# Half-row norm statistics, residual updates and turns, and a first norm gain spread by TensorE

### What is the reference?

```python
def rmsnorm(x, g):
    y = x * lax.rsqrt(jnp.mean(x * x, axis=-1, keepdims=True) + EPS)
    return y * g

mem_n = rmsnorm(mem, mem_norm_g)
for i in range(2):
    u = rmsnorm(x, mix_pre_g[i])
    h = mamba2_mixer(u, ...) if i == 0 else moba_attention(...) @ moba_w_o[0]
    x = x + rmsnorm(h, mix_post_g[i])
    u = rmsnorm(x, mem_pre_g[i])
    x = x + rmsnorm(memory_cross_attention(u, mem_n, w_q, w_kv, w_o), mem_post_g[i])
    u = rmsnorm(x, ffn_pre_g[i])
    x = x + rmsnorm((silu(gate) * up) @ w_down, ffn_post_g[i])
```

### Which lines change?

- `m_part` multiplies its last two units in four quarters, one for each token tile and half row, and signals each quarter.
- At the six boundaries the square sums, the product with the gain, the addition to x, the norm and its transposes are made in half rows of 512. The product with the gain comes ahead of the inverse root, which is applied in the operation that adds to x.
- At the inner boundaries the first token tile's hi and lo are taken between the second tile's update and its norm, and VectorE's and ScalarE's work on the third weight unit ahead moves behind both tiles' norms. The fills are given out in half units: one ahead of the first tile's transposes, two ahead of the second's, one behind. At the boundary after `wo1` the table of the silu is loaded ahead of the last turn.
- The output is stored in four halves instead of two tiles.
- The first norm's gain is read as one row of 4 KB, first in the queue, and TensorE spreads it over the partitions by a product with a row of ones; `warm` is 3, then 4, then 4 rounds of 4 matmuls instead of 10 and 6. GpSimd instead of VectorE copies one parameter row.

```diff
...
-WARM = [10, 6]
+WARM = [3, 4, 4]
...
+        def sums_in(c, half):
+            return c + 1 if c < 4 else 2 * (c - 4) + 5 + half
...
+            sp.dma_start(first_row[0:1, :], TURN_GAIN[0].unsqueeze(0)).then_inc(row_loaded, 16)
             for t in range(ST):
                 sp.dma_start(x[:, t, :], A["x"][0, t * P:(t + 1) * P, :]).then_inc(x_loaded[t], 16)
-            sp.dma_start(pre_row[:], every_row(TURN_GAIN[0])).then_inc(pre_first, 16)
...
-                sp.wait_ge(x_ready, 2 * len(POST_GAIN) - 1 + t)
-                sp.dma_start(out[0, t * P:(t + 1) * P, :], x[:, t, :]).then_inc(stored, 16)
-            sp.wait_ge(stored, 16 * ST)
+                for half in range(2):
+                    sp.wait_ge(x_ready, 4 * (len(POST_GAIN) - 1) + 2 * t + half + 1)
+                    cols = slice(half * 512, half * 512 + 512)
+                    sp.dma_start(out[0, t * P:(t + 1) * P, cols], x[:, t, cols]).then_inc(stored, 16)
+            sp.wait_ge(stored, 16 * 2 * ST)
...
+            pool.wait_ge(par_loaded, 64)
+            d_rows = slice(D_ROW, D_ROW + XT)
+            pool.tensor_copy(par_rows[d_rows, 1, :].rearrange("c (e n) -> c e n", e=2), d_pair[d_rows, :].unsqueeze(2).broadcast_to([XT, 2, HD])).then_inc(consts_made, 1)
+            pool.wait_ge(u_ready, 4)
...
-                steps = [(i, t) for i in range(n - 2) for t in range(ST)] + [(i, t) for t in range(ST) for i in (n - 2, n - 1)]
-                for i, t in steps:
-                    u = U[(name, i)]
-                    if t == 0:
-                        ready(i)
-                        pe.wait_ge(w_lo_done, u + 1)
-                    elif i == 0 and last_y:
-                        last_y()
-                    for r in range(MR):
-                        k = i * MR + r
-                        ah, al = act_hi[:, k, t * P:(t + 1) * P], act_lo[:, k, t * P:(t + 1) * P]
-                        for half in range(2):
-                            cols = slice(r * D + half * 512, r * D + half * 512 + 512)
-                            wh, wl = hi[:, u % SLOTS, cols], lo[:, u % SLOTS, cols]
-                            ins = product(bank[:, 4 + 2 * t + half, :], [(ah, wh), (ah, wl), (al, wh)],
-                                          k == 0, k == n * MR - 1)
-                    if t == ST - 1:
-                        ins.then_inc(w_used, 1)
-                    elif i == n - 1:
-                        ins.then_inc(m_half, 1)
+                def part(i, t, half, r):
+                    u, k = U[(name, i)], i * MR + r
+                    ah, al = act_hi[:, k, t * P:(t + 1) * P], act_lo[:, k, t * P:(t + 1) * P]
+                    cols = slice(r * D + half * 512, r * D + half * 512 + 512)
+                    wh, wl = hi[:, u % SLOTS, cols], lo[:, u % SLOTS, cols]
+                    return product(bank[:, 4 + 2 * t + half, :], [(ah, wh), (ah, wl), (al, wh)], k == 0, k == n * MR - 1)
+                for i in range(n - 2):
+                    ready(i)
+                    pe.wait_ge(w_lo_done, U[(name, i)] + 1)
+                    for t in range(ST):
+                        if t and i == 0 and last_y:
+                            last_y()
+                        for r in range(MR):
+                            for half in range(2):
+                                ins = part(i, t, half, r)
+                    ins.then_inc(w_used, 1)
+                for t in range(ST):
+                    for half in range(2):
+                        for i in (n - 2, n - 1):
+                            if t == 0 and half == 0:
+                                ready(i)
+                                pe.wait_ge(w_lo_done, U[(name, i)] + 1)
+                            for r in range(MR):
+                                ins = part(i, t, half, r)
+                            if t and half:
+                                ins.then_inc(w_used, 1)
+                        if not (t and half):
+                            ins.then_inc(m_quarter, 1)
 
             def turn(k, name=None, i=0):
 
 
-                if name:
-                    fill(name, i)
                 for t in range(ST):
-                    if name and t:
-                        fill_half(name, i + 1, 0)
-                    pe.wait_ge(u_ready, 2 * k + t + 1)
+                    if name:
+                        if t:
+                            fill_half(name, i, 1)
+                        fill_half(name, i + t, 0)
                     for half in range(2):
+                        pe.wait_ge(u_ready, 4 * k + 2 * t + half + 1)
...
             warm(WARM[0])
+            pe.wait_ge(row_loaded, 16)
+            for half in range(2):
+                product(bank[:, half, :], [(ones_row[0:1, :], first_row[0:1, half * 512:(half + 1) * 512])], True, True).then_inc(pre_first, 1)
+            warm(WARM[1])
             pe.wait_ge(ident_loaded, 16)
             turn(0)
 
@@ -571,7 +597,7 @@
             for r in range(2):
                 ins = pe.transpose(bank[:, 3, r * P:(r + 1) * P], par_rows[:, r, :], ident)
             ins.then_inc(par_turned, 1)
-            warm(WARM[1])
+            warm(WARM[2])
...
+            def statistic_halves(c, t, src, first, second):
+                for half, (s, count) in enumerate((first, second)):
+                    cols = slice(half * 512, half * 512 + 512)
+                    act.wait_ge(s, count)
+                    act.activation(ntmp[:, t, cols], src[:, cols], ACT.Square,
+                                   accum_out=stats[:, 0 if half else 6, c:c + 1]).then_inc(sum_ready, 1)
+                    act.wait_ge(sum_ready, sums_in(c, half))
+                    if half == 0:
+                        own.mark(act.activation(stats[:, 7, c:c + 1], stats[:, 6, c:c + 1], ACT.Identity, bias=eps_col, scale=1.0 / D))
+                own.wait()
+                own.mark(act.activation(stats[:, 1, c:c + 1], stats[:, 0, c:c + 1], ACT.Ln, bias=stats[:, 7, c:c + 1], scale=1.0 / D))
+                own.wait()
+                act.activation(stats[:, 2, c:c + 1], stats[:, 1, c:c + 1], ACT.Exp, scale=-0.5).then_inc(stat_ready, 1)
...
-                act.wait_ge(m_half, n + 1)
-                statistic(stat_col(n, 0, 0), 0, msum[0])
-                hi_upto(last + 2)
+                statistic_halves(stat_col(n, 0, 0), 0, msum[0], (m_quarter, 3 * n + 1), (m_quarter, 3 * n + 2))
+                if units_ahead(n) > last + 2:
+                    hi_upto(last + 2)
                 if POST_TURN[n] is not None:
-                    act.wait_ge(x_ready, 2 * n + 1)
-                    statistic(stat_col(n, 0, 1), 0, x[:, 0, :])
-                act.wait_ge(w_used, last + 1)
-                statistic(stat_col(n, 1, 0), 1, msum[1])
-                hi_upto(units_ahead(n))
+                    statistic_halves(stat_col(n, 0, 1), 0, x[:, 0, :], (x_ready, 4 * n + 1), (x_ready, 4 * n + 2))
+                statistic_halves(stat_col(n, 1, 0), 1, msum[1], (m_quarter, 3 * n + 3), (w_used, last + 1))
                 if POST_TURN[n] is not None:
-                    act.wait_ge(x_ready, 2 * n + 2)
-                    statistic(stat_col(n, 1, 1), 1, x[:, 1, :])
+                    turn(POST_TURN[n], actT_hi, [0])
+                    statistic_halves(stat_col(n, 1, 1), 1, x[:, 1, :], (x_ready, 4 * n + 3), (x_ready, 4 * n + 4))
+                if units_ahead(n) > last + 2:
+                    hi_upto(units_ahead(n))
...
+            act.preload_act_table_set("silu_and_others")
+            turn(7, actT_hi, [1])
...
+            def inverse_rms(c, gains=None):
+                total, _, r, v, step, result, total0, _, v0 = [stats[:, n, c:c + 1] for n in range(9)]
+                dve.wait_ge(sum_ready, sums_in(c, 0))
+                if c < 4:
+                    own.mark(dve.tensor_scalar(v, total, -0.5 / D, -0.5 * EPS, ALU.mult, ALU.add))
+                else:
+                    own.mark(dve.tensor_scalar(v0, total0, -0.5 / D, -0.5 * EPS, ALU.mult, ALU.add))
+                    if gains:
+                        gains(0)
+                    dve.wait_ge(sum_ready, sums_in(c, 1))
+                    own.wait()
+                    own.mark(dve.tensor_scalar(v, total, -0.5 / D, v0, ALU.mult, ALU.add))
+                    if gains:
+                        gains(1)
...
-                    dve.wait_ge(*((pre_loaded, 16 * k) if k else (pre_first, 16)))
-                dve.scalar_tensor_tensor(out=ntmp[:, t, :], in0=src[:, t, :], scalar=stats[:, 5, c:c + 1],
-                                         in1=pre_row[:], op0=ALU.mult, op1=ALU.mult).then_inc(u_ready, 1)
-            def turn(k, dst_hi, dst_lo):
-                for t in range(ST):
+                    dve.wait_ge(*((pre_loaded, 16 * k) if k else (pre_first, 2)))
+                for half in range(2):
+                    cols = slice(half * 512, half * 512 + 512)
+                    dve.scalar_tensor_tensor(out=ntmp[:, t, cols], in0=src[:, t, cols], scalar=stats[:, 5, c:c + 1],
```

(81 more changed lines are left out.)

### Where does the old version spend its time?

How to read it: one execution, slowest core, us unless ns; L and a number is a source line. 1 busy time by engine, 2 the same in 40 slices (tenths; PEclk the granted TensorE clock), 3 DMA queues, 4 the chain that set the end, 5 groups by cost and what they waited for, 6 DMA issues and landing times.

```text
span 957.9 us, 15627 instructions
## 1 busy us (share of the span) xinstructions
PE 925.8 (97%) x6624; PEld 858.1 (90%) x6624; DVE 568.7 (59%) x645; ACT 482.9 (50%) x654; POOL 55.2 (6%) x67
## 2 busy tenths in 40 slices
PE   8999999999999989999999999999999599999996
PEld 7999998878898889999988999987998499999885
DVE  6788466895755655554543854665844745554533
ACT  6566467763645554444434644666544544444332
POOL 1000003450000000000000220000000000000000
PEclk9999999999999999999999999999999799999999
DMA  8856444235642565555555796424652355555551
GB/s 264 267 189 190 144 148 138 90 91 193 207 169 88 180 204 187 175 175 178 191 202 176 238 271 207 132 100 132 222 172 91 110 167 184 175 175 178 201 192 44
DMA packets 121061, 163.80 MB, mean 171 GB/s; under 512 B 4076, under 2 KB 106916, under 8 KB 121012
## 3 DMA queue, kind: packets, MB, share of 16 engines
q1 hardware_dynamic: 117684, 151.99, 49.0%
q0 software_dynamic: 3328, 11.10, 3.8%
HBM read 162.01 MB, written 1.07 MB: 170 GB/s over the span
## 4 chain that ended last, share of the span: by engine, by line
PE 83%; DVE 10%; ACT 4%; issue 2%; DMA 1%; SPq 0%; DVEq 0%; POOL 0%; ACTq 0%; POOLq 0%
PE bank L449 75%; DVE w_lo L1148 2%; DVE ntmp L1211 1%; PE bank L756 1%; PE bank L727 1%; DVE x L1214 1%; DVE ntmp L1190 1%; ACT ntmp L867 1%; PE bank L645 1%; PE bank L551 1%; DMA d_pair<-in_ssm_d_dram 1%; DVE stats L1179 1%; DVE stats L1181 1%; PE bank L811 1%; DMA pre_row<-in_kv_norm_g_dram 1%
## 5 line engine op out<-in xcount | busy, mean ns | idle before, releaser
L1148 DVE TENSOR_TENSOR w_lo<-w_raw,w_hi 128x2048 fp32r<-128x2048 f32 x135 | 309.1, 2294 | 215.2 <-ACT w_hi L845 215.1
L449 PE MATMUL bank<-actT_hi,w_hi 128*128 128x256 f32 x1280 | 365.5, 286 | 3.6 <-DVE actT_lo L1198 1.6
L449 PE MATMUL bank<-actT_lo,w_hi 128*128 128x256 f32 x1280 | 363.8, 284 | 0.0
L449 PE MATMUL bank<-actT_hi,w_lo 128*128 128x256 f32 x1280 | 363.7, 284 | 0.0
L845 ACT ACTIVATE w_hi<-w_raw 128x2048 fp32r<-128x2048 f32 x135 | 256.7, 1907 | 94.7 <-DMA w_raw<-in_ffn_w_down_dram 52.8
L449 PEld LDWEIGHTS bank<-actT_hi,w_hi 128*128 128x128 f32 x1280 | 246.9, 193 | 5.8 <-issue 5.0
L449 PEld LDWEIGHTS bank<-actT_lo,w_hi 128*128 128x128 f32 x1280 | 246.9, 193 | 0.1
L449 PEld LDWEIGHTS bank<-actT_hi,w_lo 128*128 128x128 f32 x1280 | 246.9, 193 | 0.0
L449 PE MATMUL bank<-w_hi,hT_hi 128*128 128x512 f32 x176 | 68.6, 390 | 0.0
L449 PE MATMUL bank<-w_lo,hT_hi 128*128 128x512 f32 x176 | 68.6, 390 | 0.0
L449 PE MATMUL bank<-w_hi,hT_lo 128*128 128x512 f32 x176 | 68.5, 389 | 0.0
(11 more groups left out here) (209 smaller groups left out, 1293.1 us busy)
## 6 DMA issues: line engine op xcount, KB each, us to landing
w_raw<-in_ffn_w_gu_dram SPq DMA_DIRECT2D x44, 1024.0 KB, 5.1
w_raw<-in_ffn_w_down_dram SPq DMA_DIRECT2D x22, 1024.0 KB, 4.9
w_raw<-in_ssm_w_in_dram SPq DMA_DIRECT2D x20, 1024.0 KB, 5.4
w_raw<-in_mem_w_kv_dram SPq DMA_DIRECT2D x16, 1024.0 KB, 5.5
w_raw<-in_ssm_w_out_dram SPq DMA_DIRECT2D x8, 1024.0 KB, 5.0
w_raw<-in_mem_w_q_dram SPq DMA_DIRECT2D x8, 1024.0 KB, 5.4
w_raw<-in_mem_w_o_dram SPq DMA_DIRECT2D x8, 1024.0 KB, 5.0
w_raw<-in_w_kv_dram SPq DMA_DIRECT2D x8, 1024.0 KB, 5.6
```

Of the source, the lines that this page charges most:

```text
L449: ins = pe.matmul(dst, a, b, start=first and n == 0, stop=last and n == len(passes) - 1, skip_group_check=True)
L1148: dve.tensor_tensor(lo[:, s, :], raw[:, s, :], hi[:, s, :].bitcast(F32), ALU.subtract).then_inc(w_lo_done, 1)
```

### How fast was the old version?

| what | us |
|---|---|
| median of 3 runs | 960.06 (960.03 to 960.82) |
| the profiled execution | 959.71, its span in the trace 957.9 |
| TensorE matmuls busy | 925.8 (97% of the span) |
| VectorE busy | 568.7 (59%) |
| ScalarE busy | 482.9 (50%) |
| GpSimd busy | 55.2 (6%) |
| granted TensorE clock, mean | 0.989 |

### What happened to the run time?

The kernel needs nearly the same time, 0.19% less.

| | us |
|---|---|
| before, median | 960.05 (20 executions, 958.76 to 961.29) |
| changed, median | 958.37 (20 executions, 955.61 to 961.28) |
| ratio | 0.9981, 95% interval 0.9974 to 0.9988 |
| profiled execution of the changed kernel | 955.78, its span 954.0 |

The kernel is 1.7 us (0.2%) faster, where 10 us were forecast. Its executions lie in three groups, near 955.8, 958.4 and 960 us; the profiled one belongs to the shortest, so its trace shows 4 us of gain, more than the median has.

What follows compares the result with a forecast made beforehand. TensorE was taken to bound the kernel, the change acting on its waits at the start, boundaries and end. Terms 1.7 + 4 + 4.4 + 0.7 = 10.8 us, taken as 10, gave 950.0 us, range 946.5 to 953.5.

Steps and rivals of the forecast that it cites:

- 1.7 at the end: Behind the last product: halves take 0.5 us of squares and 1.3 of gain product off the chain; 1.7 us.
- 4 at the boundary after `wo1`: Boundary without fills, TensorE idle 10.4 us: savings of 1.8, 0.5, 0.7 and 1.0, together 4 us.
- 4.4 at the four boundaries with fills: Each idles 1.33 us; earlier second-tile rows and weight splits behind the norms save about 1.1 each, 4.4 us.
- The step on the start: Kernel start: halved norm and parameter copy off VectorE's path save 0.7 us, perhaps eaten by the clock.
- squares and gain product: Boundary without fills: the end's two savings, first half's squares and gain product under the last quarter of matmuls; 1.8 us.
- half of the last norm: Boundary without fills: transposes run under the norm's second half; 0.7 us.
- the 0.5 us for squares of the new x under its addition: Boundary without fills: squares of the new x run under the addition's second half; 0.5 us.
- the 1.0 us for a second tile that no longer queues behind the first on ScalarE: Boundary without fills: second tile no longer waits behind the first's full-row squares on ScalarE; 1.0 us.

Runs made afterwards that it cites:

- the second measurement: The changed kernel, untouched, profiled again: 959.36 us, ratio 0.999 (0.9978 to 1.0001) to the kernel before.

### Why was the prediction wrong: the boundaries paid, the addresses and the start took it back?

The forecast was 10 us: 1.7 at the end, 4 at the boundary after `wo1`, 4.4 at the four boundaries with fills, 0.7 at the start, 10.8 in sum. Measured were 1.7 us (958.37 for 960.05, ratio 0.9981). Of the missing 9 us, some 4.5 went to the addresses, 2.3 to the boundary after `wo1`, 0.5 to the boundaries with fills, and the start, forecast as a gain, gave nothing or took up to 0.9 us.

**The main cause: the change moves most of the activations in memory, and 816 matmuls become 5 ns slower.** The sum had no term for it. The half sums need three more rows in the statistics tile (`[P, 6, 32]` to `[P, 9, 32]`), which is placed ahead of y, hT and oT; all of them move by 384 bytes in each partition. The 128x512 matmuls with a stationary tile from there (192 on y, 96 on oT, 528 on hT) went from a mean of some 390 to some 395 ns, and from a pitch of 227 to one of 232.5 ns in `down0`; the 192 on actT, which doesn't move, kept their means (390 to 396 ns by group, within 1 ns). With the pitch of `down0` for all, 816 x 5.5 ns = 4.5 us. Two runs show it: the changed kernel with the statistics tile elsewhere and everything else at its old address took 954.45 us, where the changed kernel beside it took 959.36; and the kernel before with nothing but the larger tile took 964.03 us against 959.71.

**The step on the start had the wrong sign in the long executions.** The forecast gave 0.7 us for halving the first norm and freeing VectorE of the parameter copy. That part is right: with the old gain load and the old warming put back, the first product starts at 15.87 us against 16.79 before, 0.9 us earlier. But the spread of the gain by TensorE was counted as free, and it isn't. The first norm waits for it, and 16 warming matmuls stand between it and the first transposes. In the first profile the spread took 2.14 us, those 16 matmuls 1.92, and the first product started at 15.58 us. In another execution of the same kernel spread and warming took 3.78 and 3.59 us, and the first product started at 18.18; there the granted clock then fell to 0.50 (1.2 GHz) behind the first products too, so that the z units began 2.9 us later than before instead of 1.2 earlier. Without the 16 matmuls, and with a spread of 3.77 us, the first product started at 16.71 and the kernel took 956.17 us; with the whole old start it took 956.53. Compared by their ratios to the kernel before (0.9971 and 0.9972, where the changed kernel had 0.9981 and 0.999), the new start costs 0.9 to 1.8 us. Their intervals overlap (0.9960 to 0.9983 and 0.9962 to 0.9981 for these two, 0.9974 to 0.9988 and 0.9978 to 1.0001 for the changed kernel), so the mechanism is in the traces, but the size is an estimate.

In these traces the first matmuls of an execution run at half speed, and how many of them do differs from one to the next. Page "TensorE: Matmul & The Clock Gate" of the Trainium skill, Part 1 (The HAM clock gate), says the same: TensorE is at 1.2 GHz when cold and 2.4 GHz when warm, and one kernel was seen with 6, 11 or 14 slow matmuls at its start. The traces agree: 12 warming matmuls take 2.72 us (227 ns each) and 16 later ones 1.92 us (120 ns each). The granted clock in the windows reads 1.00 in the slow execution up to 18 us all the same, because the trace's record of the clock has its first entry, the rise to the full level (2.4 GHz), at 12.8 us; the durations show the lower level ahead of it. That rise comes at 4.5 to 5.7 us in the four traces whose start is that of the kernel before (40 warming matmuls in a row from 1.6 us on). With the new start (12 warming matmuls, then the spread) it comes at 4.8 us in the first trace and at 11.0, 12.8 and 12.1 in three others: with the old addresses, in the changed kernel again, and without the 16 matmuls. Which part of the new start delays it was not tried.

**The boundary after `wo1`: 1.7 us, not 4.** At the first token tile squares and gain product left the chain as forecast (1.6 of 1.8 us), and half of the last norm did (0.5 of 0.7). The terms that failed are the 0.5 us for squares of the new x under its addition, and the 1.0 us for a second tile that no longer queues behind the first on ScalarE. The chain of waits there, before:

```profile
745.91 1.24 DVE x L1214
747.17 1.16 ACT ntmp L867 x2
...
749.49 1.02 DVE ntmp L1190
...
751.38 1.29 DVE ntmp L1211
...
752.70 1.24 DVE x L1214
...
753.96 1.16 ACT ntmp L867 x2
...
756.27 1.30 DVE ntmp L1190
...
757.61 1.98 PE bank L551 x8
```

and after:

```profile
742.36 0.77 DVE x L1273
743.15 0.73 ACT ntmp L896 x2
...
745.99 1.42 DVE ntmp L1244 x2
...
747.47 0.61 DVE ntmp L1268
...
748.30 0.69 DVE ntmp L1268
...
749.52 0.76 DVE x L1273
750.31 0.73 ACT ntmp L896 x2
...
753.13 0.76 DVE ntmp L1244
753.94 1.98 PE bank L573 x8
```

From the addition to x to the norm of that tile the chain takes 3.58 us before (745.91 to 749.49) and 3.63 after (742.36 to 745.99), for the second tile 3.57 and 3.61. Halving the square sums brings nothing. ScalarE in the changed kernel, by time:

```profile
743.15 0.63 ACT L896 ACTIVATE ntmp<-x 128x512 f32<-128x512 f32 x1 [1.61 <-DVE x L1273]
...
743.69 0.19 ACT L896 ACTIVATION_READ_ACCUMULATOR ntmp<-x 128x1 f32 x1
...
743.91 0.30 ACT L900 ACTIVATE stats<-stats,small 128x1 f32<-128x1 f32 x1
...
744.11 0.62 ACT L896 ACTIVATE ntmp<-x 128x512 f32<-128x512 f32 x1
```

The squares start 0.47 us sooner behind the start of the addition (0.79 us for 1.26), but take 0.52 us longer (743.15 to 744.83, where it was 747.17 to 748.33): two halves have the cost of an instruction and of reading out the sum twice, and the first half's mean (0.30 us, L900) stands between them. Where one square sum of a row took 1.06 us, a half takes 0.63, and each is followed by 0.19 us of reading out. Page "VectorE: DVE Perf Modes" of the Trainium skill, section "The TRN2 errata", has a fixed cost for each instruction of VectorE and ScalarE on operands in SBUF; the trace agrees, with 0.63 us for half the work of 1.06. Nor was ScalarE what the second tile waited for: before, its sums and root were done there at 750.45 us, but VectorE was in the first tile's norm until 750.77. In the changed kernel VectorE too comes to the second tile's gain product only behind that norm (747.47 to 748.99), so from the norm's end to the second addition are 2.1 us, where it was 1.9. What was saved is the first tile's gain product (3.60 us from the last matmul of that tile to the addition before, 2.04 after) and half of the last norm ahead of the transposes (1.34 to 0.81). Together with the small losses that is 1.7 us, 18.86 for 17.18.

**The boundaries with fills: 3.9 us, forecast 4.4.** The forecast took the 1.33 us that TensorE idles after `mo` for all four. With the old addresses, where the pitch is equal, the lead over the kernel before grows by 1.4 us at the boundary after `w_out`, 1.6 after `wo0` and 1.05 after `mo`. TensorE idled there for 1.3, 2.45 and 1.3 us before, and for 0, 1.0 and 0 us in the changed kernel. After `down0` the lead changes by -0.2, and the idle time stays (1.56 and 1.55 us). There the chain goes another way: the next norm's gain row shares its tile with the one in use, is asked for only when both tiles are normed, and comes last. In the changed kernel:

```profile
539.08 5.62 DMA pre_row<-in_kv_norm_g_dram
...
544.72 2.74 DVE ntmp L1244 x4
547.46 2.21 DVE w_lo L1190
```

It is issued 2.5 us earlier than before (541.60), but its load takes 5.62 us for 4.89 and the norm that uses it 2.74 for 2.48, so the product behind it starts 1.53 us earlier (549.81 for 551.34), no more than the 1.56 us of lead that the kernel had ahead of the boundary. Why this load takes longer wasn't tried.

**The end: right.** 1.7 us were forecast; from the last matmul to the span's end are 5.95 us, where it was 7.88: 1.9 us. The gain product of the first half ran under the last quarter of matmuls: the last addition begins 2.0 us behind the last matmul, where it was 3.6.

**What is settled and what isn't.** With old addresses and old start the kernel takes 952.74 us, 6.9 less than before: some 0.9 at the start and the boundaries and the end. Of that, some 4.5 go to the addresses and 0.9 to 1.8 to the new start, which leaves 0.6 to 1.5 us. Measured were 1.7 us, and in the second measurement 0.35 (959.36 for 959.71), which isn't clear of noise (ratio 0.9978 to 1.0001). What the executions near 958.4 us do was not profiled; those near 956 and 960 were. Why a stationary tile 384 bytes further on is slower stays open: only two places were compared. Nor do all matmuls on a moved tile lose: those of 256 columns whose stationary tile is narrower and moved too kept their means, 405 ns on xtok and mV (64 columns wide) and some 280 ns on the projection of dt (32 columns).

### What carries over to other kernels?

- When a tile grows, everything placed behind it moves. Compare the mean duration of matmuls that the change doesn't touch, group by group, before the schedule is blamed; pad or place small tiles at the end so that the big operands keep their addresses.
- Work for TensorE at a kernel's start may run at half speed, here until 4.8 us in one execution and until 12.8 in another. A product on the path of the first norm should not be followed by warming matmuls that the next transposes have to queue behind.
- Halving an operation pays only where the overlap that it opens is worth more than the second half's fixed cost: the halved squares gained 0.47 us by overlap and lost 0.52 by their cost. And taking a queue off one engine pays only if the waiting tile isn't held by another engine as long.

### What did the runs show of the hardware that was not expected?

- The place of a stationary tile in memory changed the pitch of 128x512 float32r matmuls from 227 to 232.5 ns (a shift of 384 bytes in each partition; the tiles began 128 bytes behind a multiple of 512 before and on one after). The three-pass products of 256 columns on the weights, actT and memT, which had not moved, showed no such change (means of 282 to 291 ns, group by group within 1 ns in both kernels).
- The first 32 matmuls of the same kernel took 2.72 + 2.14 + 1.92 = 6.8 us in one execution and 2.72 + 3.78 + 3.59 = 10.1 us in another. The rise to the full clock stands at 4.8 us in the one trace and at 12.8 in the other, and the windows ahead of it read 1.00 in both.
